# Parting the 32 small products of an inverse level into two steps, parting the cross queries' norm from their products, and a new order

## The edit

The scheduler's steps `lq` and `tq` become two steps each, `(…, 0)` and `(…, 1)`, of 16 products (four blocks `c` of four diagonal parts `b`). Only the second signals VectorE, and other steps may come between. The bank is taken at the first and held to the second. VectorE's own work on the result is unchanged. The norm of the cross queries, `cqn`, is a step apart from `cq`; the scheduler may place it and what else waits on ScalarE and VectorE on its own. The scheduler's model of instruction fetch has 128 in place of 256 as its reserve. The tiles `gk3 fk2 gv3` of the weights' stream come as `gv3 gk3 fk2`, and all ranks are new.

```diff
-    return [(("lq", p, h), 1., [("D", .28)]), (("tq", p, h), 1., [("D", .28)]), (("flip", p, h), 0, [("D", .38)])]
+    return [((n, p, h, g), .3, g * [("D", .35)]) for n in ("lq", "tq") for g in range(2)] + [(("flip", p, h), 0, [("D", .38)])]
...
-FETCH, FETCH_RATE = 256, 45.
+FETCH, FETCH_RATE = 128, 45.
...
-    return 32 if step[0] in ("lq", "tq") else 8 if step[0] in ("lt", "tlt") and step[-1] == 5 else 0
+    return 16 if step[0] in ("lq", "tq") else 8 if step[0] in ("lt", "tlt") and step[-1] == 5 else 0
...
-               (("xT", 1, 1), .44, [("D", .69)]), (("cq", 1), 5.2, [("A", 1.35), ("D", .69), ("A", .5), ("D", .69)]),
+               (("xT", 1, 1), .44, [("D", .69)]), (("cq", 1), 5.2, []), (("cqn",), 0, [("A", 1.35), ("D", .69), ("A", .5), ("D", .69)]),
...
-                 (("norm", 1), ("cq", 1)), (("cq", 1), ("cqT",)),
+                 (("norm", 1), ("cqn",)), (("cq", 1), ("cqn",)), (("cqn",), ("cqT",)),
...
-            if small_products(step) > 16:
+            if small_products(step) > 8:
                 at_best = max(at_best, fetched_at + (4 * small_products(step) - fetched) / FETCH_RATE)
...
+            def blocks16(step, lhs, rhs):
+
+                n, p, h, part = step
+                last = (n, p, h, 1)
+                if part == 0:
+                    wait_free(pe, *last)
+                for c in range(4 * part, 4 * part + 4):
+                    for b in range(4):
+                        rows = slice(32 * b, 32 * b + 32)
+                        op = mm(bank("U%d" % h)[rows, 16 * c:16 * c + 16], lhs(c, rows), rhs(c, rows), start=True, stop=True)
+                if part:
+                    signal(op, *last)
+
+            def lq(p, h, part):
+
+                if part == 0:
+                    pe.wait_ge(sem["inv_step"], INV_COUNT * (p + 1))
+                blocks16(("lq", p, h, part), lambda c, rows: ltT[c // 4][h][rows, c % 4, rows],
+                         lambda c, rows: packed[rows, of_pair(p, h, c):of_pair(p, h, c) + 16])
+
+            def tq(p, h, part):
+                if part == 0:
+                    pe.wait_ge(*emptied("lq", p, h, 1))
+                blocks16(("tq", p, h, part), lambda c, rows: turned[rows, of_pair(p, h, c):of_pair(p, h, c) + 32],
+                         lambda c, rows: lt_p[rows, h, 16 * c:16 * c + 16])
...
```

More of the change, by code:

```diff
@@ L64 @@
 FKV = [("f" + "kv"[v], i) for i in range(FT) for v in range(2)]
-STREAM = [(tile[:-1], int(tile[-1])) for tile in """gk0 gv0 fk0 gk1 gq1 gv1 gq0 fq0 fv0 fq3 fk1 fq2 fq1 gk2 gv2 fv1 z0 z1 gq2 gk3 fk2 gv3 fv2 fk3 z3 gq3
+STREAM = [(tile[:-1], int(tile[-1])) for tile in """gk0 gv0 fk0 gk1 gq1 gv1 gq0 fq0 fv0 fq3 fk1 fq2 fq1 gk2 gv2 fv1 z0 z1 gq2 gv3 gk3 fk2 fv2 fk3 z3 gq3
 z2 fv3""".split()]
@@ L153, in reader_of @@
 def reader_of(step):
-    return {"proj": ("evac",) + step[1:4], "sq": ("rbc", step[-1]), "k_t": ("k_d",) + step[1:],
+    return {"proj": ("evac",) + step[1:4], "sq": ("rbc", step[-1]), "k_t": ("k_d",) + step[1:], "cq": ("cqn",),
             "gate": ("rows",)}.get(step[0], step)
@@ L160 @@
 LATE = 2
-FETCH, FETCH_RATE = 256, 45.
+FETCH, FETCH_RATE = 128, 45.
 def small_products(step):
-    return 32 if step[0] in ("lq", "tq") else 8 if step[0] in ("lt", "tlt") and step[-1] == 5 else 0
+    return 16 if step[0] in ("lq", "tq") else 8 if step[0] in ("lt", "tlt") and step[-1] == 5 else 0
 GATE_US = .93
[L170 to L174, removed]
+RANK = {n: i for i, level in enumerate("""conv2 ; norm0 ; conv7 ; conv6 ; conv4 ; tail0 ; fk0 ; conv0 ; fv3 ; scan0 ; fk1 ; ff0 ; out0 ; unit0 unit1 ; z0 ;
+unit2 ; negs0 ; acc0 ; attout0 ; gates0 ; q0 ; fv1 ; fv2 ; load_x0 ; fk2 ; own0 ; unit3 ; att0 ; parts0 ; woutf0 ; fq0
+; fv0 ; prep0 ; mem0 ; square0 ; gdnout0 ; x0 ; split0 ; conv5 ; fk3 ; load0 ; main0 ; conv1 ; conv3""".split(";")) for n in level.split()}
+LATER = {"conv0": (4, 4.5), "conv6": (2, 12.5), "conv7": (9, 26.5), "ff0": (35, -0.5), "parts0": (15, 28.5), "split0":
+(8, 22.5), "x0": (1, 14.5)}
 SLACK = 0.17
@@ L315, in make_order @@
         for h in range(2):
-            after(("lq", p, h), ("inv", p, len(INV_STEPS) - 1))
+            after(("lq", p, h, 0), ("inv", p, len(INV_STEPS) - 1))
     after(("dec", 0, 0), ("prep",))
@@ L438, in make_order @@
     lag, pause, cold = .07, 3.4, 11.
-    begins = lambda s: not (s[0] in ("proj", "ck", "cv") and s[-1] or s[0] == "gate" and s[1] or s[0] in ("wout", "ff")
+    begins = lambda s: not (s[0] in ("proj", "ck", "cv", "lq", "tq") and s[-1] or s[0] == "gate" and s[1] or s[0] in ("wout", "ff")
                             or s in (("woutf", 1), ("wco", 2), ("cq", 1)))
-    lasts = {"proj": KT - 1, "ck": 3, "cv": 3, "gate": KT - 1}
+    lasts = {"lq": 1, "tq": 1, "proj": KT - 1, "ck": 3, "cv": 3, "gate": KT - 1}
     holder, bank_free = {}, {}
@@ L503 @@
 PARTIAL = [("gate", k) for k in range(KT - 1)] + [("woutf", 0), ("woutf", 1), ("wout", 0), ("wout", 1), ("cq", 0), ("wco", 1)]
+PARTIAL += [(n, p, h, 0) for n in ("lq", "tq") for p in range(PAIRS) for h in range(2)]
 for _s in ORDER:
@@ L966, in of_pair @@
                 return 2 * P * h + 32 * c
[L968 to L981, removed]
+            def blocks16(step, lhs, rhs):
[19 more added lines that the diff above has]
+                         lambda c, rows: lt_p[rows, h, 16 * c:16 * c + 16])
             def lt(g, h, l):
                 if l == 5:
-                    pe.wait_ge(*emptied("tq", g // 2, h))
+                    pe.wait_ge(*emptied("tq", g // 2, h, 1))
                     u = P * (2 * h + g % 2)
@@ L1499, in norm, with cqn @@
                 rsqrt(*(n_sc[:, i - 1, j:j + 1] for j in range(3)), 1.0 / D, "n_ss", "n_ln", "n_r", i)
-            def cq_(part):
-                if part == 0:
-                    return
+            def cqn():
                 act.wait_ge(sem["n_r"], 1)
@@ L1582, in _ @@
                     "fqT": fqT, "fksq": fksq, "fkss": fkss, "vturn": vturn, "scores": scores, "turn": turn,
-                    "onorm": onorm, "mixT": mixT_, "norm": norm, "cq": cq_, "cqT": cqT_, "xs": xs, "xpT": xpT_, "co": co,
+                    "onorm": onorm, "mixT": mixT_, "norm": norm, "cqn": cqn, "cqT": cqT_, "xs": xs, "xpT": xpT_, "co": co,
                     "ck": ck_, "ckT": ckT, "cv": cv, "xT": xT, "part": part, "relu": relu, "ffT": ffT})
@@ L1836, in inv, with lq, tq @@
                         ts_(halves_of[:, :, side, :], halves_of[:, :, side, :], keep, None, ALU.mult).then_inc(sem["inv_step"], 1)
[L1838 to L1844, removed]
+            def lq(p, h, part):
+                if part == 0:
+                    return
+                dve.wait_ge(*full("lq", p, h, 1))
+                ts_(lt_p[:, h, 0:P], bank("U%d" % h, P), odd_row, None, ALU.mult).then_inc(out_of(("lq", p, h, 1)), 1)
+            def tq(p, h, part):
+                if part == 0:
+                    return
+                dve.wait_ge(*full("tq", p, h, 1))
                 filled = packed[:, 2 * P * h:2 * P * (h + 1)].rearrange("p (c two j) -> p c two j", c=8, j=BASE)[:, :, 0, :]
                 stt(filled, bank("U%d" % h, P).rearrange("p (c j) -> p c j", c=8), minus_odd, filled, ALU.mult, ALU.add
-                    ).then_inc(out_of(("tq", p, h)), 1)
+                    ).then_inc(out_of(("tq", p, h, 1)), 1)
             def flip(p, h):
-                dve.wait_ge(*emptied("tq", p, h))
+                dve.wait_ge(*emptied("tq", p, h, 1))
                 cols = slice(2 * P * h, 2 * P * (h + 1))
@@ L2102, in _ @@
                     "turn": turn, "pv": pv, "onorm": onorm, "mixT": mixT_, "wout": wout, "wco": wco, "xT": xT,
-                    "cq": cq_, "xs": xs, "xpT": xpT_, "memg": memg, "ck": ck_, "part": part, "ffT": ffT, "out": out_})
+                    "cqn": cqn, "xs": xs, "xpT": xpT_, "memg": memg, "ck": ck_, "part": part, "ffT": ffT, "out": out_})
 _NAMES = ["xt", "x_mine", "pad", "memx", "memtok", "wstream", "wgate", "wblocks", "consts", "vecs", "rowv"]
```

## The computation

```python
proj = rms_norm(x, g_mix) @ w_in            # FoX q|k|v|f, GDN q|k|v|beta|decay|gate
oA = forgetting_attention(q, k, v, f)       # 8 heads of 64
# gated delta rule, 4 heads of 128, in chunks
L = jnp.where(strict, einsum("bhncd,bhnsd->bhncs", k_beta, k) * decay, 0.0)
T = lax.linalg.triangular_solve(eye + L, eye, left_side=True, lower=True)   # the inverse
...
x = x + concat([oA, oB]) @ w_out
cq = rms_norm(rms_norm(x, g) @ w_cq, g_q)   # cross queries, 4 heads of 128
x = x + cross_attention(cq, ck, cv) @ w_co  # 256 memory tokens
x = x + square(relu(rms_norm(x, g) @ w_mlp1)) @ w_mlp2
```

## The kernel as it stood

| | |
|---|---|
| time, median of 2 runs | 545.65 us (545.47 to 545.83) |
| the profiled execution | 546.38 us |
| its slowest core, span | 544.6 us, mean granted clock 0.969 |
| the other cores, span | 539.7 to 542.6 us |
| TensorE busy | 507.0 us (93%) |
| TensorE weight loads (they overlap) | 384.4 us |
| VectorE / ScalarE busy | 351.5 / 244.0 us |
| first wait of TensorE, for the first x | 11.6 us |

### Profiler output for the unedited kernel

One profiled execution on the slowest core, in us unless ns is written; L12 is line 12 of the kernel. 1 busy time (PEld: TensorE's weight loads), 2 busy tenths in 40 slices (PEclk: granted clock), 3 DMA queues, 4 the chain that ended last, 5 costly groups with the idle time before them and its releaser, 6 DMA issues.

```text
span 544.6 us, 8150 instructions; the slowest of 8 cores (539.7 to 544.6 us)
## 1 busy us (share of the span) xinstructions
PE 507.0 (93%) x3232; PEld 384.4 (71%) x3232; DVE 351.5 (65%) x596; ACT 244.0 (45%) x413; POOL 5.0 (1%) x11
## 2 busy tenths in 40 slices
PE   1999999988899999999999999979899889999997
PEld 0777788677677778888786787766444457888886
DVE  3796876968467674654648576636404347888884
ACT  4826546731323153426342015252403439888882
POOL 0000100000000000000000000000000000000000
PEclk9999999998799999999999659989999999999999
DMA  8912124022101011311110100059699658999900
GB/s 215 321 47 77 40 77 117 0 79 78 41 1 40 2 39 40 117 39 39 40 39 0 40 14 30 1 160 348 256 329 317 249 171 308 323 336 337 351 28 39
DMA packets 9780, 69.77 MB, mean 128 GB/s; under 512 B 1136, under 2 KB 1392, under 8 KB 6800
## 3 DMA queue, kind: packets, MB, share of 16 engines
q1 hardware_dynamic: 9744, 69.26, 38.6%
HBM read 68.73 MB, written 0.52 MB: 127 GB/s over the span
## 4 chain that ended last, share of the span: by engine, by line
PE 77%; DVE 10%; DMA 5%; ACT 4%; issue 2%; SPq 0%; DVEq 0%; ACTq 0%
PE ps L882 29%; PE ps L1249 8%; PE ps L1238 8%; PE ps L853 4%; PE ps L1131 4%; PE ps L961 4%; DMA block<-wblocks 3%; PE ps L847 3%; PE ps L903 3%; PE ps L1106 2%; PE ps L1028 2%; PE ps L1088 2%; PE ps L868 2%; PE ps L1021 2%; PE ps L1214 1%
## 5 line engine op out<-in xcount | busy, mean ns | idle before, releaser
L882 PE MATMUL ps<-x_hi,w_hi 128*128 128x512 f32 x256 | 109.6, 428 | 2.1 <-DVE f_in L1736 0.9
L882 PE MATMUL ps<-x_lo,w_hi 128*128 128x512 f32 x256 | 102.6, 401 | 0.0
L882 PE MATMUL ps<-x_hi,w_lo 128*128 128x512 f32 x256 | 102.5, 400 | 0.0
L2087 DVE TENSOR_TENSOR part_lo<-block,part_hi 128x1024 fp32r<-128x1024 f32 x64 | 74.7, 1220 | 18.1 <-ACT part_hi L1558 18.1
L1558 ACT CAST part_hi<-block 128x1024 fp32r<-128x1024 f32 x64 | 64.3, 1047 | 5.5 <-PE ps L1249 2.3
L882 PEld LDWEIGHTS ps<-x_hi,w_hi 128*128 128x128 f32 x256 | 49.7, 194 | 14.5 <-issue 3.9
L882 PEld LDWEIGHTS ps<-x_hi,w_lo 128*128 128x128 f32 x256 | 49.6, 194 | 11.2
L882 PEld LDWEIGHTS ps<-x_lo,w_hi 128*128 128x128 f32 x256 | 49.9, 195 | 8.7 <-issue 0.5
L1271 ACT ACT_TABLE_LOAD x21 | 26.9, 1283 | 45.8 <-DVE kf L1756 18.8
L1131 PE MATMUL ps<-block,memT 128*128 128x512 f32 x64 | 29.2, 593 | 0.0
L1238 PE MATMUL ps<-part_hi,xg_hi 128*128 128x512 f32 x64 | 26.3, 411 | 0.0
(11 more groups left out here) (297 smaller groups left out, 860.6 us busy)
## 6 DMA issues: line engine op xcount, KB each, us to landing
block<-wblocks SPq DMA_DIRECT2D x22, 2048.0 KB, 12.7
wraw<-wstream SPq DMA_DIRECT2D x28, 512.0 KB, 3.9
x_raw<-xt SPq DMA_DIRECT2D x6, 512.0 KB, 13.4
kf<-xt SPq DMA_DIRECT2D x2, 512.0 KB, 7.5
mem_tok<-memtok SPq DMA_DIRECT2D x2, 512.0 KB, 18.1
memT<-memx SPq DMA_DIRECT2D x1, 1024.0 KB, 7.7
cst<-consts SPq DMA_DIRECT2D x1, 708.0 KB, 14.0
x_own<-x_mine SPq DMA_DIRECT2D x1, 512.0 KB, 24.8
```

The costliest lines, as they stand in the source:

```text
L882: op = mm(bank(bank_of(last)), w[:, k, :], r[:, k, halves[h]], start=(k == 0 and a == 0), stop=(k == KT - 1 and a == 2))
L2087: tt_(part_lo[SLOT[B_FF + n // QUARTERS]][:, n % QUARTERS, :], raw_part(n), part_hi[:, n % HI_SLOTS, :].bitcast(F32), ALU.subtract).then_i ...
```

## On the chip

Change in run time: -0.82%.

| | before | after |
|---|---|---|
| time, median | 545.57 us (10 runs) | 541.1 us (11 runs) |
| ratio, 95% interval | 1 | 0.9918 [0.9903, 0.9934] |
| the profiled execution | 546.38 us | 541.45 us |
| slowest core, span and clock | 544.6 us, 0.969 | 539.7 us, 0.984 |
| spans, mean of the eight cores | 541.7 us | 535.6 us |

The kernel became 0.8% faster, 4.5 us. The mean core gained 6.1 us, the slowest less, since the cores now lie further apart (532.6 to 539.7 us, before 539.7 to 544.6). Some executions, of either kernel, had one die at a lower clock; the median times in this document count them, the ratios and their intervals leave them out.

The account below looks back on a forecast made before the run. TensorE, busy 507.0 of 544.6 us, was taken to bound the kernel nearly everywhere. From 545.65 us, 3 for the clock, 1 for the issue wait and 0.2 for the tail were taken off: about 541.5 us, range 534.5 to 548 us.

Parts of the forecast that it names:

- The main cause: At the two inverse levels, steps of 16 with projection pieces between shorten small-product runs and give 3 us; new ranks counted nothing.
- What brought the clock down: In 303 to 306 us, the clock fell at a run of small products, the first round of both halves, 64 products.
- The clock's size: Inverse levels, near 137 and 304 us: 3 us taken back of the time lost to the low clock.
- 8 us called an upper bound: Low-clock losses summed: 2.9 us in 141 to 147, 1.05 in 303 to 306, 2.0 in 308 to 312, 2.0 in 316 to 320.
- The fear that vector steps would take over the path: At the inverse levels, vector steps would take over part of the path, so 8 us was only an upper bound.
- The wait for issue: In the middle of a run of small products, a 1.50 us wait for nothing but issue should mostly go: 1 us.
- The tail: Before the queries' turn, TensorE waits 1.4 us behind a norm that stays on the path; freeing its order gives 0 to 0.5 us.
- The way to slower: A parted level holds its bank longer, the vector chain lengthens, the low stretch from 303 to 322 grows 10 us: 550.5 us.

## Review

### Why the prediction was right in its number and wrong in its cause

- **The total.** Forecast were 541.5 us in 534.5 to 548; 541.1 us were measured. TensorE's full occupation as the bound held: it is 93% busy in both kernels, and all of the gain is clock and waits.
- **The main cause.** The prediction said that steps of 16 small products with large ones between keep the clock up, and counted nothing for the rest of the change, new ranks and order. The first half of its mechanism was right: with seven projection pieces (21 large products) put ahead of the second level in place of between its steps, the time went from 541.1 to 547.34 us, and the clock there from 0.998 to 0.891, which is the kernel before. But the parting is not what put them there. With the halves of each step joined again the kernel took 540.15 us. With the old kernel's undivided steps and ranks and only the weights streamed as `gv3 gk3 fk2` in place of `gk3 fk2 gv3`, it took 540.9 us. And with the change whole but the weights in their old order it took 547.01 us, no gain (ratio 1.0008, interval 0.9986 to 1.0030). The main cause of the gain is the weights' order: `gv3` comes two tiles earlier, so the last head's keys and values are complete before `fk2`. The vector chain of the inverse then ends while nine projection pieces of `fk3` are still undone, in place of three, and these give TensorE large products through the level. That the gain was put down to the parting, and nothing counted for the order, was the step that failed.
- **Clock or waits.** The gain is not the level's clock alone. In the changed kernel with the weights' old order the clock over 270 to 345 us was 1.00 on all cores, since other large work stood between the steps. But TensorE was idle there for 4.3 us in place of 2.6 us, and that work was missing from 345 to 385 us, where the mean clock was 0.895 in place of 0.950. Taken together the nine pieces seem to bring enough large work for both stretches; that is an argument, and no run tests it apart.
- **What brought the clock down.** The prediction read it off the slowest core: the first round of the second level, 64 small products in a row. On three of the eight cores the clock did fall during or right behind them. On the five others it stayed at 1.00 there and fell some 5 us later, in a wait of 1.10 us for VectorE or as it ended. And with the halves joined six of eight cores ran the same 64 products in a row with no fall in the level. So a run of small products alone is not shown to be the cause; no run parts it from the waits of TensorE that stand near it.
- **The clock's size.** 3 us were taken for the clock, out of 8 us called an upper bound in one core's second and first level. It was none, for it left out the windows between those shown: on that core the clock was low from 303.9 to 324.4 us (10.2 us lost, with 2.9 us in the first level). Over 270 to 345 us the mean core lost 8.2 us of full-clock time before and 0.2 us after, over 125 to 160 us 3.3 and 1.8 us, and the output projection began 7.5 us earlier. The term was too small by about half. The fear that vector steps would take over the path did not come true: idle time over 270 to 345 us fell too, from 4.1 to 2.6 us.
- **The wait for issue.** The 1.50 us inside a run of 32 small products were to go, for 1 us. They went on that core, and the issue waits of the mean core fell from 3.8 to 2.5 us. The size was right, but the gain does not rest on it: with the halves joined they were 3.0 us, and with the weights' order alone 4.7 us, at the same time of 540 to 541 us.
- **The tail.** The freed norm of the cross queries was to give 0 to 0.5 us. It cost instead: the stage from the output projection to the end went from 150.1 to 151.5 us. The wait for the norm stayed at 1.4 us on four cores and was 2.5 to 3.2 us on the others. On the slowest core ScalarE waited 4.06 us for a load of MLP weights whose casts now stand ahead of the norm, and TensorE 2.8 us behind it. The prediction had priced the norm's own chain and not what may be put ahead of it. The norm directly behind its products, all else as changed, cost more (544.4 us for the kernel, 155.0 us for the stage): TensorE then stood 2.5 us on every core, until just after copies on ScalarE that the casts had held up. With the tail in the order of the kernel before, and the weights' new order, the wait was 1.4 us on all cores and the stage took 150.3 us.
- **Why the sum was right all the same.** By luck: its errors cancel. The clock and issue terms were too small by 3.5 us (4 us for the 7.5 us gained ahead of the output projection), the tail was off by 1.6 us, and the slowest core gained 4.9 us where the mean core gained 6.1.
- **The way to slower** was a longer vector chain behind parted steps, with the low stretch 10 us longer and 5 us lost (545.65 and 5 make 550.65 us, not 550.5). With the old ranks and the old weights' order the parted steps did that: 9.3 us idle in the level, a clock of 0.824 in place of 0.891, and the output projection 5.1 us later. That kernel took 565.43 us; another 12.8 us of its loss lay behind the start of the output projection, which the prediction had not foreseen.

The Trainium skill, "TensorE: Matmul & The Clock Gate", Part 1, says that the array's clock is throttled by default, to 1.2 of 2.4 GHz, and that activity releases the throttle. The traces agree as to the two levels, 0.50 (1.2 GHz) and 1.00 (2.4 GHz), and as to the release: with the halves joined, on the slowest core, the clock came back at 297.6 us, while TensorE had been running large products from 292.64 us on.

### What to carry to other kernels

When small products must be done, look for what large work is left at that time and keep it there: its amount, set by how early the vector chain before them starts, was worth 4.5 us here, and the size of the small steps nothing measurable. Large work is finite: spent between small steps in one stage it is missing in the next. With the weights in their old order it kept the level's clock at 1.00, and the scan behind then ran at 0.50 to 0.58 for 15 us on the slowest core. A low clock read on one core should be looked for on all: here it fell at another place on five of eight. And a change that bundles a new step with a new order should be run with each alone before the step is given the credit.

### What the runs showed of the hardware that was not expected

- The clock fell both in the midst of work and in a wait. On the slowest core of the kernel before it fell at 303.9 us, inside a run of 128 records of 32x32 weights with 16 columns that had begun at 303.17 us behind a wait of 0.46 us. On four other cores it fell while TensorE waited 1.10 us for VectorE.
- The same run of 128 records need not bring it down: five cores of the kernel before went through it, and through the large products behind it, at 1.00 (0.39 us a product, 0.63 us at the low level), and so did six cores of the kernel with joined steps.
- How long the clock stayed low went with the work behind: from 290.8 to 297.6 us on a core where large products came next, from 303.9 to 324.4 us on one where small steps and waits for VectorE did.
- The same order falls on some cores and not on others: with the weights' order alone the clock over 270 to 345 us was 0.91 on three cores, 0.95 on one and 0.98 on four.
